# The last down projection and the last gate projection in two passes of 512 tokens, with the last norm spread over three engines

## The diff under test

`passes` goes through a weight matrix twice: over all 16 channel blocks for the first 512 tokens, then, in the opposite order of weight blocks, for the second 512. The last `keep` blocks of the first pass stay in their slots and the others are loaded a second time (three for the last down projection, four for the last gate projection). Four slots are added in the space of the first MLP input, which is no longer in use. `down_last` and `pg_last` replace the last `down` and `pg` of the second half; `norm_tt` and `final_tt` do a norm for one tile of 512 tokens as side jobs, with stores of 256 KB. In the very last norm five of 16 tiles have their gain applied ahead by ACT and are scaled by POOL.

```diff
--- before.py
+++ after.py
@@ -393,19 +393,20 @@
     def begin(self):
         self.next = 0
         self.issued = 0
+        self.offs = [O_W + 8192 * i for i in range(4)]
         self.free_slots = [0, 1, 2, 3]
-        self.limit = 4
+        self.allowed = set(self.free_slots)
         self.slot = {}
 
     def base(self, k):
-        return O_W + 8192 * self.slot[k]
+        return self.offs[self.slot[k]]
 
     def prefetch(self):
         while self.issued < len(self.seq) and self.free_slots:
             s_ = self.free_slots.pop(0)
             k = self.issued
             self.slot[k] = s_
-            self.B.dma("pool", f"w{s_}", self.B.carve(O_W + 8192 * s_, [128, 4096], BF16), self.seq[k])
+            self.B.dma("pool", f"w{s_}", self.B.carve(self.offs[s_], [128, 4096], BF16), self.seq[k])
             self.issued += 1
 
     def get(self, src):
@@ -426,14 +427,22 @@
         if self.B.dry:
             return
         s_ = self.slot[k]
-        if s_ < self.limit:
+        if s_ in self.allowed:
             self.free_slots.append(s_)
             self.free_slots.sort()
         self.prefetch()
 
     def shrink(self, n):
-        self.limit = n
+        self.allowed = set(range(n))
         self.free_slots = [s_ for s_ in self.free_slots if s_ < n]
+
+    def grow(self, offs):
+        for o in offs:
+            self.allowed.add(len(self.offs))
+            self.free_slots.append(len(self.offs))
+            self.offs.append(o)
+        if not self.B.dry:
+            self.prefetch()
 
 class Filler:
 
@@ -1290,6 +1299,78 @@
             W.free(k_)
         W.free(kp)
 
+    def passes(src, keep):
+
+
+        kept = {}
+        for tt in range(2):
+            for b_ in (range(8) if tt == 0 else range(7, -1, -1)):
+                k_ = kept[b_] if b_ in kept else W.get(src[b_])
+                for n in range(2):
+                    yield tt, 2 * b_ + n, W.view(k_)[:, :, 128 * n:128 * n + 128]
+                if tt == 0 and b_ >= 8 - keep:
+                    kept[b_] = k_
+                else:
+                    W.free(k_)
+
+    def down_last(c, uT, keep):
+        for tt, kc, wv in passes(T["w_down"][8 * c:8 * c + 8], keep):
+            ts_ = slice(512 * tt, 512 * tt + 512)
+            o = dense([(wv[:, q, :], uT[:, q, ts_]) for q in range(KC)])
+            B.tt("dve", R[:, kc, ts_], R[:, kc, ts_], o, ALU.add)
+            cnt[0] += 1
+            square_in(R[:, kc, ts_], tt, kc == (0 if tt == 0 else 14), SQ2[cnt[0] % 2])
+            side_run(1)
+            if tt == 0 and kc == KC - 1:
+                side.extend(norm_tt(h2b, gple, 0))
+        side_run(len(side))
+        side.extend(norm_tt(h2b, gple, 1))
+
+    def pg_last(half, hsrc, keep):
+        kp = W.get(T["w_pp"])
+        B.dma("pool", "pt", pT, T["p"][:, 1024 * half:1024 * half + 1024].rearrange("(k p) t -> p k t", p=128))
+        wp = W.view(kp, 2, 2048)
+        for tt, kc, wv in passes(T["w_pg"], keep):
+            ts_ = slice(512 * tt, 512 * tt + 512)
+            o1 = dense([(wv[:, q, :], hsrc[:, q, ts_]) for q in range(KC)])
+            o2 = dense([(wp[:, q, 128 * kc:128 * kc + 128], pT[:, q, ts_]) for q in range(2)])
+            cnt[0] += 1
+            tg = TG[cnt[0] % 2]
+            B.act(tg, o1, AF.Tanh, scale=0.5)
+            B.stt(tg, tg, 1.0, o2, ALU.add, ALU.mult)
+            B.stt(R[:, kc, ts_], tg, 0.5, R[:, kc, ts_], ALU.mult, ALU.add)
+            square_in(R[:, kc, ts_], tt, kc == (0 if tt == 0 else 14), XST[cnt[0] % 3])
+            if tt == 1 and kc in (3, 6, 9, 12, 13):
+                B.act(R[:, kc, ts_], R[:, kc, ts_], AF.Copy, scale=gfin[:, kc:kc + 1])
+            side_run(1)
+            if tt == 0 and kc == KC - 1:
+                side_run(len(side))
+                side.extend(final_tt(half, 0))
+        W.free(kp)
+        side_run(len(side))
+        for f in final_tt(half, 1, 0, True):
+            f()
+
+    def norm_tt(dst, g, tt, delay=2):
+        out = [nop] * delay + [lambda: norm_stats(tt)]
+        for kc in range(KC):
+            out.append(lambda kc=kc: norm_apply(dst, R[:, kc, 512 * tt:512 * tt + 512], g, kc, tt))
+        return out
+
+    def final_tt(half, tt, delay=2, split=False):
+        out = [nop] * delay + [lambda: norm_stats(tt)]
+        ts_ = slice(512 * tt, 512 * tt + 512)
+        for kc in range(KC):
+            def f(kc=kc):
+                if split and kc in (3, 6, 9, 12, 13):
+                    B.tt("pool", R[:, kc, ts_], R[:, kc, ts_], rstd[:, tt, :], ALU.mult)
+                else:
+                    norm_apply(R, R[:, kc, ts_], gfin, kc, tt)
+                t0 = 1024 * half + 512 * tt
+                B.dma("sp", f"o{kc % 4}", T["out"][128 * kc:128 * kc + 128, t0:t0 + 512], R[:, kc, ts_])
+            out.append(f)
+        return out
+
     nop = lambda: None
 
     def norm_side(dst, g, src=None, delay=2):
@@ -1350,14 +1431,12 @@
     side_run(len(side))
     down(0, uT0, False)
     down(1, uT1, False)
-    for c in (2, 3):
-        up(h2b, c, uT0)
-        down(c, uT0, c == 3)
-    for f in norm_side(h2b, gple, delay=0):
-        f()
-    pg(1, h2b)
-    for f in final_side(1, delay=0):
-        f()
+    W.grow([O_H1 + 8192 * i for i in range(4)])
+    up(h2b, 2, uT0)
+    down(2, uT0, False)
+    up(h2b, 3, uT0)
+    down_last(3, uT0, 5)
+    pg_last(1, h2b, 4)
 
 def blocks(w, cols, k0=0, nk=16):
 
```

## The program it belongs to

```python
def rmsnorm(x, g):
    xf = x.astype(jnp.float32)
    y = xf * lax.rsqrt(jnp.mean(xf * xf, axis=-1, keepdims=True) + EPS)
    return (y * g.astype(jnp.float32)).astype(x.dtype)
...
        x = x + merged @ w_o[i]
        u = rmsnorm(x, g_mlp[i]) @ w_up[i]                      # 2048 -> 8192
        x = x + jnp.square(jax.nn.relu(u)) @ w_down[i]          # 8192 -> 2048
        ple_gate = jax.nn.sigmoid(rmsnorm(x, g_ple[i]) @ w_ple_gate[i])   # 2048 -> 2048
        x = x + ple_gate * (p[i] @ w_ple_proj[i])               # 256 -> 2048
    return rmsnorm(x, g_final)
```

## The kernel as it stood

| what | before |
|---|---|
| time, median of 3 runs (lowest to highest) | 4769.85 us (4332.23 to 4876.35) |
| the profiled execution: time, span | 4335.78 us, 4334.7 us |
| spans of the 8 cores | 4321.0 to 4334.7 us |
| PE busy | 4099.4 us (95%) |
| DVE, ACT, POOL busy | 1799.5 (42%), 1351.4 (31%), 750.3 us (17%) |
| read from HBM, written to it | 560.28 MB, 50.33 MB |
| chain that ended last: PE, issue, DVE, DMA, ACT, POOL | 83%, 5%, 5%, 3%, 2%, 1% |

### Its profile

One profiled execution on the slowest core, in us unless ns is written; L12 is line 12 of the kernel. 1 busy time (PEld: TensorE's weight loads), 2 busy tenths in 40 slices (PEclk: granted clock), 3 DMA queues, 4 the chain that ended last, 5 costly groups with the idle time before them and its releaser, 6 DMA issues.

```text
span 4334.7 us, 64025 instructions; the slowest of 8 cores (4321.0 to 4334.7 us)
## 1 busy us (share of the span) xinstructions
PE 4099.4 (95%) x21545; PEld 1931.7 (45%) x21545; DVE 1799.5 (42%) x3959; ACT 1351.4 (31%) x2647; POOL 750.3 (17%) x1257
## 2 busy tenths in 40 slices
PE   3899999997899999999999999999999999999996
PEld 1454545443444444444444444444444444444432
DVE  4576767778766643222413211212133412121144
ACT  3366676676655540120111010101113200101122
POOL 1112222222333320120130000000303100000222
PEclk9999999998999999999999999999999999999998
DMA  6213131311022345665586444444444854444434
GB/s 168 59 43 74 26 74 26 74 45 25 21 41 46 80 109 112 128 144 117 132 189 144 77 78 78 77 75 75 76 78 73 176 135 78 78 78 74 79 66 107
DMA packets 92738, 372.50 MB, mean 86 GB/s; under 512 B 9984, under 2 KB 14336, under 8 KB 62976
## 3 DMA queue, kind: packets, MB, share of 16 engines
q0 software_dynamic: 33808, 242.27, 32.0%
q1 hardware_dynamic: 58608, 126.13, 9.2%
HBM read 560.28 MB, written 50.33 MB: 141 GB/s over the span
## 4 chain that ended last, share of the span: by engine, by line
PE 83%; issue 5%; DVE 5%; DMA 3%; ACT 2%; POOL 1%; DVEq 0%; SPq 0%; ACTq 0%; POOLq 0%
PE pb L299 80%; DMA big<-x 3%; DVE big L264 2%; ACT big L246 2%; DVE big L274 2%; PE pb L311 2%; PE pb L306 1%; POOL big L267 1%; POOL big L264 0%; DVE big L267 0%; DVE big L281 0%; DMA big<-p 0%; DVEq L356 0%; DVE big L278 0%; SPq L320 0%
## 5 line engine op out<-in xcount | busy, mean ns | idle before, releaser
L299 PE MATMUL pb<-big 128*128 128x512 bf16 (+4 forms) x19158 | 3950.4, 364 | 132.7 <-DVE big L267 48.3
L299 PEld LDWEIGHTS pb<-big 128*128 128x128 bf16 (+1 forms) x19158 | 1803.7, 98 | 2138.7 <-issue 286.6
L246 ACT ACTIVATE big<-pb 128x512 f32<-128x512 f32 (+11 forms) x888 | 532.4, 605 | 2041.2 <-PE pb L299 1842.1
L246 ACT ACTIVATE big<-big 128x512 f32<-128x512 f32 (+16 forms) x770 | 602.7, 787 | 648.1 <-DVE big L274 371.6
L274 DVE SCALAR_TENSOR_TENSOR big<-big 128x512 bf16<-128x512 f32 (+5 forms) x880 | 644.7, 753 | 165.0 <-ACT big L246 85.4
L267 DVE TENSOR_TENSOR big<-big 128x512 bf16<-128x512 f32 (+5 forms) x413 | 267.6, 652 | 647.4 <-ACT big L246 636.8
L267 POOL TENSOR_TENSOR big<-big 128x512 f32<-128x512 f32 (+4 forms) x484 | 416.6, 867 | 602.2 <-ACT big L246 578.9
L267 DVE TENSOR_TENSOR big<-big,pb 128x512 f32<-128x512 f32 x256 | 176.1, 688 | 700.9 <-PE pb L299 700.8
L264 DVE TENSOR_SCALAR_CACHE_REDUCE big<-pb 128x512 f32<-128x512 f32 (+3 forms) x640 | 388.9, 610 | 67.0 <-DVE big L264 15.1
L274 DVE SCALAR_TENSOR_TENSOR big<-big,pb 128x512 f32<-128x512 f32 (+1 forms) x304 | 185.6, 611 | 470.0 <-PE pb L299 323.5
L246 ACT ACTIVATE big<-pb,big 128x128 bf16<-128x128 bf16 (+4 forms) x532 | 236.3, 465 | 229.5 <-PE pb L299 117.0
(11 more groups left out here) (28 smaller groups left out, 285.1 us busy)
## 6 DMA issues: line engine op xcount, KB each, us to landing
big<-w_up POOLq DMA_DIRECT2D x64, 1024.0 KB, 10.0
big<-w_down POOLq DMA_DIRECT2D x64, 1024.0 KB, 9.8
big<-w_in POOLq DMA_DIRECT2D x52, 1024.0 KB, 9.1
big<-x SPq DMA_DIRECT2D x16, 1024.0 KB, 10.6
ga_s<-big SPq DMA_DIRECT2D x64, 256.0 KB, 2.4
big<-ga_s SPq DMA_DIRECT2D x32, 512.0 KB, 7.4
big<-x SPq DMA_DIRECT2D x64, 256.0 KB, 7.0
big<-w_pab POOLq DMA_DIRECT2D x16, 1024.0 KB, 8.3
```

Source lines behind the costliest of these rows:

```text
L246: self.op("act", lambda e: e.activation(out=out, in_=in_, func=func, **kw), 180.0 + 0.9 * width(in_) + (190.0 if accum is not None else 0. ...
L299: self.op("pe", lambda e: e.matmul(out, lhsT=lhsT, rhs=rhs, start=start, stop=stop, **kw), max(54.0, width(rhs) / 2.4) * (2.0 if rhs.dtype ...
```

## Timing with the edit

Change in run time: -0.62%.

The ratio of the time after to the time before is 0.9938, with a 95% interval of 0.9909 to 0.9966: 0.6% faster, some 27 us of 4336 (the mean of 4332.23 and 4339.47, two of the times before), well inside 2%. The profiled execution took 4306.68 us, beside 4335.78 before; its next in time took 4307.78.

What follows compares the result with a forecast made beforehand. The prediction took TensorE to bound the kernel, idle at the norm before the last gate projection and in the tail. 15 + 15 = 30 us off 4332.23, the lowest time before, gave 4302 us, range 4291 to 4317.

Steps and rivals of the forecast that it cites:

- its first term: Norm between last down and last gate projection: TensorE's 26.3 us gap, 51 matmuls worth 11.0 us in it, about 15 us lost.
- its second: Tail after the last projection: half the output leaves under the second gate pass, first scaling comes earlier; 15 us in all.
- the sentence that eleven scalings on VectorE, 7.4 us, and five on POOL, 6.5 us, run side by side and hide under the stores: Last norm's second half: eleven VectorE scalings (7.4 us) and five on POOL (about 1.3 us each, 6.5) hide under the stores.
- that add: Tail before the change: late POOL add at 4300.75, said to stand behind the other half's Ln and Exp on ACT.
- 14 us remain for the stores: Tail: 16 stores move 8.4 MB in 28.0 us and set the end; with half leaving earlier, 14 us remain.
- The earlier first scaling: Last norm: without the other half's Ln and Exp on ACT, the first scaling comes 1 us earlier.
- The seven blocks loaded a second time: Strongest way to end slower: each reloaded 1 MB block leaves TensorE waiting some 10 us, giving 4372 us; slower by over 2%: 0.02.
- The forecast of a change within 2%: Whole kernel: chance 0.97 of a time within 2%, 0.01 of faster and 0.02 of slower by over 2%.

## Review

### Why the prediction was right in its first term and wrong in the size of its second

**The main cause.** The change took 14.0 us out of the wait of TensorE at the norm before the last gate projection and 9.3 us out of the tail behind it, both measured from the same earlier store to the end of the last projection (897.3 us before, 883.3 after) and from there to the end (37.6 and 28.3). With the last down projection put back as it was, alone, the first stretch went back to 897.9 us and the kernel took 4325.04 us; with the last norm and all its stores put back to the end, alone, the tail went back to 35.1 us and the kernel took 4317.57 and 4327.88 us in its two shortest executions.

**The gap at the norm: right.** The prediction took the 26.3 us between two solid stretches of matmuls, subtracted 11 us for the matmuls that ran in it, and expected 15 us back. 14.0 came back, and no wait of TensorE is left there: the chain that ended last has breaks of 0.05 us in that place.

**The tail: right in kind, too large in size.** It expected 15 us, because stores set the end and half of them would leave earlier. 9.3 came. The step that failed here is the sentence that eleven scalings on VectorE, 7.4 us, and five on POOL, 6.5 us, run side by side and hide under the stores. They took 12.49 us and held the stores up. The two engines' timelines on core 4 in narrow windows (start us, us; a count of 2 spans two instructions, of which the second starts the next line):

```profile
4287.05 3.51 DVE L274 SCALAR_TENSOR_TENSOR big<-big 128x512 f32<-128x512 f32 x2 [6.38 <-ACT big L246]
4288.81 3.41 DVE L274 SCALAR_TENSOR_TENSOR big<-big 128x512 f32<-128x512 f32 x2
4290.48 3.41 DVE L274 SCALAR_TENSOR_TENSOR big<-big 128x512 f32<-128x512 f32 x2
4292.15 3.41 DVE L274 SCALAR_TENSOR_TENSOR big<-big 128x512 f32<-128x512 f32 x2
4293.81 3.73 DVE L274 SCALAR_TENSOR_TENSOR big<-big 128x512 f32<-128x512 f32 x4
...
4288.30 3.38 POOL L267 TENSOR_TENSOR big<-big 128x512 f32<-128x512 f32 x2
4289.97 3.37 POOL L267 TENSOR_TENSOR big<-big 128x512 f32<-128x512 f32 x2
4291.64 3.37 POOL L267 TENSOR_TENSOR big<-big 128x512 f32<-128x512 f32 x2
4293.31 1.70 POOL L267 TENSOR_TENSOR big<-big 128x512 f32<-128x512 f32 x1
```

While POOL works, both start a tile every 1.67 us: they take turns, and a tile on POOL holds VectorE up for 1.67 - 0.67 = 1.00 us. Five such tiles cost more than the five scalings of 0.67 us that they spare: 5 x 0.33 = 1.7 us. With all 16 tiles on VectorE alone the scalings took 10.69 us instead of 12.49, a difference of 1.8, and 0.67 us each though the stores ran beside them; so it is POOL's share that slows them, and not the stores.

The Trainium skill, "SBUF — State Buffer", section "SBUF: two separate sides", says that VectorE and GpSimd share one pair of ports to the on-chip memory under an exclusive lock that is held for a whole instruction, and counts a VectorE operation with two inputs there, against a GpSimd operation that reads there, among those that need it. This trace agrees in that the two alternate, and not in full: a POOL operation of this size alone took 1.27 us, so two whole instructions in turn would make 0.67 + 1.27 = 1.94 us, and a pair took 1.67. The Trainium skill, "Perfetto Trace Analysis", section "Optimizing Scalar/DVE Operations", draws the conclusion that moving operations between the two engines might not help. Here it cost 1.8 us.

The trace before had the price. In the last norm's timeline six scalings on VectorE, with one POOL add among them, took

```profile
4300.20 5.07 DVE L274 SCALAR_TENSOR_TENSOR big<-big 128x512 f32<-128x512 f32 x6 [2.44 <-ACT big L246]
4300.75 1.32 POOL L267 TENSOR_TENSOR big<-big 128x512 f32<-128x512 f32 x1 [4.69 <-ACT big L246]
```

which is 6 x 0.67 + 1.05 us. The prediction named that add, and read it only as a late one. With 1.05 us in place of nothing for each of the five tiles, the eleven scalings come to 11 x 0.67 + 5 x 1.05 = 12.6 us.

**What the slow scalings did to the stores.** The prediction let 14 us remain for the stores, half of 28. SyncE issues the stores in an order fixed in the program. Its starts on core 4, in narrow windows:

```profile
4288.96 0.81 SPq L320 DMA_DIRECT2D out<-big  x2
4290.63 0.33 SPq L320 DMA_DIRECT2D out<-big  x1
4292.30 0.33 SPq L320 DMA_DIRECT2D out<-big  x1
4294.01 0.33 SPq L320 DMA_DIRECT2D out<-big  x1
```

Up to 4294.1 it has issued five, though eight tiles were done: VectorE's fifth starts at 4293.81 and POOL's fifth at 4293.31, in the timelines above. One store follows each tile of VectorE, 1.67 us apart. From the first scaling to the end it took 19.2 us in the mean of the cores; with POOL's tiles stored from ACT's queue, on semaphores of their own, 17.6; with VectorE alone 14.5, and 13.7 from the first store, beside the 14 that the prediction had reckoned. That run's tail, 24.1 us, is 13.5 shorter than before, close to the 15 forecast. So the size that was off is the price of POOL's share, put at nothing, and not the halving of the stores.

**The smaller terms.** The earlier first scaling was expected to bring 1 us: from the last projection to the scalings that run on without a break it is 9.1 us in the mean, against 10.0. It gave nothing to the end: the first store starts 11.0 us after the last projection, against 10.8 before, because VectorE's first tile now takes 1.84 us beside POOL's (4287.05 to 4288.89 on core 4, the store at 4288.96). With VectorE alone it starts 10.4 us after it. The seven blocks loaded a second time, the way in which the time was to come out at 4372 us, cost no time: the transfers of the slowest core moved 379.84 MB instead of 372.50, and TensorE waited for none of them.

**The time.** 4302 us was worked out from 4332.23, the lowest time before, with a range of 4291 to 4317. Here a second step failed: the lowest time was taken for the kernel's time, though the median before was already 4769.85. Two executions after the change, 4306.68 and 4307.78 us, lie in the range, but the median of four, 4366.64, lies 49.6 us above its top, with 4425.5 and 5006.37 among them. No term of the sum stands for times like these, and what brings them about stays open. The forecast of a change within 2% held.

That the two profiled times differ by 29.1 us, so near to the 30 forecast, is in part luck. The slowest core after reached the first store 4.4 us sooner than the slowest before (3395.1 and 3399.5), ahead of anything that was changed; 23.3 us in the mean of the cores can be put down to the change.

### What to carry to other kernels

A norm that stands alone between two matrix products can be hidden by cutting the tokens in two and going through the weights twice, if slots are free for the blocks of the second pass: here that took 14.0 us off the stretch, and the 7 MB of extra loads in the two projections kept TensorE waiting for nothing. Before a second engine is given a share of elementwise work, look in the trace for a place where both already run together and divide: five tiles on POOL cost VectorE 1.00 us each where they spared it 0.67. Where one queue issues stores in a fixed order, look at what is done and not yet issued: here five stores were issued when eight tiles were done. And compare a tail from the first store as well as from the first scaling: here the scaling came 0.9 us sooner and the store no sooner.

### What the runs showed of the hardware that was not expected

VectorE and POOL alternate tile by tile on 128x512 float32 operands, a pair every 1.67 us, on all eight cores: eleven scalings took 12.48 or 12.49 us on each.

Most of the scatter between the cores lies ahead of the change. With the change in, the cores reach the first store of the output at 3384.1 to 3395.1 us, but from there to the end of the last projection each took 883.25 to 883.48; the tails differ again, from 27.1 to 30.5. A difference of a few microseconds in that stretch, which the times cannot resolve, is plain when it is measured from the nearest event that the kernels share.
